# Cutting the last output columns into pieces of 384 and 128 instead of 256 and 256

**Trace summary.** The page is one execution under the profiler, slowest core; times in us unless marked ns, Lnnn a source line. Parts: engine busy times, 40 slices in busy tenths (PEclk is TensorE's granted clock), DMA queues, the critical chain, the costliest instruction groups (busy, mean ns, idle before and its releaser), DMA issues.

```text
span 1170.0 us, 13097 instructions
## 1 busy us (share of the span) xinstructions
PE 985.1 (84%) x5388; PEld 478.9 (41%) x5388; DVE 311.7 (27%) x689; ACT 133.2 (11%) x324; POOL 65.7 (6%) x40
## 2 busy tenths in 40 slices
PE   9999999967777677987999999999767767778866
PEld 8875653323213223342488766433132132232422
DVE  2365352201101101130354763522111111112203
ACT  2124010000000000000132221000000000000002
POOL 3100000000000000000082300000000000000000
PEclk9999999989879989988999999999899898799888
DMA  9925989999999999999993547899999999999996
GB/s 371 413 85 213 416 312 421 425 427 428 427 429 429 428 429 425 429 425 423 412 391 144 216 176 327 309 422 429 427 428 427 428 429 427 429 427 426 425 422 251
DMA packets 40162, 442.44 MB, mean 378 GB/s; under 512 B 4482, under 2 KB 4866, under 8 KB 13092
## 3 DMA queue, kind: packets, MB, share of 16 engines
q1 hardware_dynamic: 39956, 441.48, 90.5%
q10 hardware_dynamic: 144, 0.12, 0.0%
HBM read 440.53 MB, written 1.05 MB: 377 GB/s over the span
## 4 chain that ended last, share of the span: by engine, by line
PE 55%; DMA 36%; DVE 3%; SPq 3%; issue 2%; ACT 1%; DVEq 0%; POOL 0%; POOLq 0%
PE psum L1956 53%; DMA sb_weights<-moe_w_down 31%; DMA sb_weights<-moe_w_gate 5%; SPq L731 2%; SPq L737 1%; PE psum L2619 1%; DVE sb_weights L1815 1%; PE psum L2199 0%; DVE sb_hT L1203 0%; PE psum L2487 0%; DVE sb_x L1835 0%; ACT sb_weights L1100 0%; PE psum L1994 0%; DVE sb_small L1168 0%; PE psum L1967 0%
## 5 line engine op out<-in xcount | busy, mean ns | idle before, releaser
L1956 PE MATMUL psum<-sb_weights,sb_hT 128*32 128x512 f32 (+3 forms) x2312 | 422.5, 612 | 102.4 <-DMA sb_weights<-moe_w_gate 59.8
L1956 PE MATMUL psum<-sb_weights 128*32 128x512 f32 (+10 forms) x1784 | 351.8, 543 | 41.4 <-DMA sb_weights<-moe_w_down 35.3
L1956 PEld LDWEIGHTS psum<-sb_weights,sb_hT 128*32 128x32 f32 (+2 forms) x2312 | 140.4, 127 | 360.8 <-issue 278.5
L1956 PEld LDWEIGHTS psum<-sb_weights 128*32 128x32 f32 (+5 forms) x1784 | 143.2, 142 | 233.3 <-issue 186.0
L1828 DVE TENSOR_TENSOR sb_hn<-sb_hn,psum 128x512 f32<-128x512 f32 x72 | 49.4, 686 | 223.7 <-PE psum L1956 223.5
L1956 PE MATMUL psum<-sb_hT,sb_weights 128*128 128x256 f32 (+1 forms) x400 | 88.8, 380 | 0.6 <-DVE sb_hT L1203 0.5
L1956 PEld LDWEIGHTS psum<-sb_hT,sb_weights 128*128 128x128 f32 (+1 forms) x400 | 74.0, 187 | 12.8 <-issue 1.1
L1956 PE MATMUL psum<-sb_weights,sb_x 128*128 128x192 f32 (+2 forms) x448 | 72.1, 320 | 6.4 <-issue 5.7
L1956 PEld LDWEIGHTS psum<-sb_weights,sb_x 128*128 128x128 f32 x448 | 69.1, 203 | 11.1 <-issue 9.9
L1820 DVE COPY sb_weights<-psum 96x512 f32<-96x512 f32 (+1 forms) x20 | 13.7, 686 | 178.5 <-PE psum L1956 178.5
L1815 DVE TENSOR_TENSOR sb_weights<-sb_weights,psum 96x512 f32<-96x512 f32 (+1 forms) x22 | 15.0, 683 | 151.6 <-PE psum L1956 151.6
(11 more groups left out here) (230 smaller groups left out, 470.2 us busy)
## 6 DMA issues: line engine op xcount, KB each, us to landing
sb_weights<-moe_w_gate SPq DMA_DIRECT2D x58, 2048.0 KB, 24.6
sb_weights<-moe_w_down SPq DMA_DIRECT2D x58, 2048.0 KB, 27.0
sb_weights<-moe_w_up SPq DMA_DIRECT2D x48, 2048.0 KB, 27.1
sb_weights<-moe_w_up SPq DMA_DIRECT2D x22, 1024.0 KB, 19.8
sb_weights<-moe_w_gate SPq DMA_DIRECT2D x24, 512.0 KB, 7.1
sb_weights<-od_w_in_units SPq DMA_DIRECT2D x6, 2048.0 KB, 27.3
sb_weights<-ev_w_in_units SPq DMA_DIRECT2D x5, 2048.0 KB, 25.1
sb_weights<-moe_w_up SPq DMA_DIRECT2D x16, 512.0 KB, 10.4
```

The source lines that it names most:

```text
L1956: return nc.tensor.matmul(o, l, r, start=start, stop=stop, skip_group_check=True)
```

**Starting point.**

| | before |
|---|---|
| time, median of 3 runs | 1170.35 us (1170.03 to 1171.16) |
| time of the profiled execution | 1171.89 us |
| span in the profile | 1170.0 us |
| PE busy | 985.1 us (84%) |
| DVE busy | 311.7 us (27%) |
| ACT busy | 133.2 us (11%) |
| DMA | 442.44 MB, mean 378 GB/s |
| chain that ended last | PE 55%, DMA 36%, DVE 3% |

**Reference program.**

```python
for layer in range(DEPTH):
    h = rmsnorm(x, norm_mix[layer])
    mix = even_mixer(h, ...) if layer % 2 == 0 else odd_mixer(h, ...)   # ends in  ... @ w_out
    x = x + mix
    h = rmsnorm(x, norm_ffn[layer])
    x = x + hierarchical_moe(h, ...)

def hierarchical_moe(h, w_grp, b_grp, w_exp, b_exp, w_gate, w_up, w_down):
    grp_p = jax.nn.softmax((h @ w_grp + b_grp).astype(jnp.float32), axis=-1)
    g_w, g_idx = lax.top_k(grp_p, 1)
    exp_logits = (h @ w_exp + b_exp).reshape(b_, t_, N_GROUPS, EXP_PER_GROUP)
    sel = jnp.take_along_axis(exp_logits, g_idx[..., None], axis=2)[:, :, 0]
    e_w, e_idx = lax.top_k(jax.nn.softmax(sel, axis=-1), TOP_K_IN_GROUP)
    ...
    for e in range(N_EXPERTS):
        hid = jax.nn.silu(h @ w_gate[e]) * (h @ w_up[e])
        y = y + gates[..., e:e + 1] * (hid @ w_down[e])
```

**Patch.** The last two pieces are now three blocks (4 to 6, 384 columns) and one block (7, 128 columns). The adds, transposes, copies and sums of squares follow the new bounds. On PE the transposition of the last piece is put in front of the logits of tile 1's left half (which wait for nothing new), where it stood behind them. On DVE the copy of the last transposed piece is put in front of `ranked` and the first one-hot, where it stood behind them. The places of the rest, the logits of tile 0 between the two pieces among them, stay.

```diff
--- before.py
+++ after.py
@@ -574,6 +574,7 @@
             return u.rearrange("p (q f n) -> p f q n", q=4, f=FT)[:, :, q:q + n]
 
         QUARTER_OUT_BANKS = (7, 5)
+        LAST_BLOCKS = ((4, 7), (7, 8))
         QUARTER_TURN_BANKS = (1, 4)
 
         LAST_BANKS = (2, 3, 4)
@@ -885,15 +886,15 @@
                     total = sumsq[:, at:at + 1]
                     cols = slice(half * HALF, (half + 1) * HALF)
                     if n % 2 and k == 3:
-                        cols = slice(2 * QUARTER, 3 * QUARTER)
+                        cols = slice(LAST_BLOCKS[0][0] * P, LAST_BLOCKS[0][1] * P)
                     if n % 2 and k:
                         act.wait_ge(sumsq_done, stages(n) + k)
                     scrap = squared[:, 0:cols.stop - cols.start] if n % 2 else hn[:, t, cols]
                     nc.scalar.activation(scrap, x[:, t, cols], ACT.Square, accum_out=total).then_inc(sumsq_done, 1)
                     if n % 2 and k == 3:
-                        cols = slice(3 * QUARTER, D)
+                        cols = slice(LAST_BLOCKS[1][0] * P, D)
                         act.wait_ge(x_half, 5 * (n // 2) + 5)
-                        nc.scalar.activation(squared[:, QUARTER:HALF], x[:, t, cols], ACT.Square,
+                        nc.scalar.activation(squared[:, cols.start - HALF:HALF], x[:, t, cols], ACT.Square,
                                              accum_out=sumsq_last[:, n // 2:n // 2 + 1]).then_inc(sumsq_done, 1)
                     if n % 2 and half:
                         square_roots(n, t)
@@ -1393,8 +1394,10 @@
 
                 def add_quarter(q):
                     dve.wait_ge(out_psum, 5 * layer + 4 + q)
-                    xs = x[:, 1, (2 + q) * QUARTER:(3 + q) * QUARTER]
-                    nc.vector.tensor_tensor(xs, xs, psum[:, QUARTER_OUT_BANKS[q], 0:QUARTER], ALU.add).then_inc(x_half, 1)
+                    first, end = LAST_BLOCKS[q]
+                    xs = x[:, 1, first * P:end * P]
+                    nc.vector.tensor_tensor(xs, xs, psum[:, QUARTER_OUT_BANKS[q], 0:(end - first) * P], ALU.add
+                                            ).then_inc(x_half, 1)
 
                 def turned_half(t, r):
                     dve.wait_ge(hT_psum, stages(n) + OUT_ORDER.index((t, r)) + 1)
@@ -1403,9 +1406,10 @@
 
                 def turned_quarter(q):
                     dve.wait_ge(hT_psum, stages(n) + 4 + q)
-                    nc.vector.tensor_copy(x_blocks(1, 1)[:, 2 * q:2 * q + 2, :],
-                                          psum[:, QUARTER_TURN_BANKS[q], 0:QUARTER].rearrange("p (j t) -> p j t", j=2)
-                                          ).then_inc(hT_done, 1)
+                    first, end = LAST_BLOCKS[q]
+                    nc.vector.tensor_copy(x_blocks(1, 1)[:, first - 4:end - 4, :],
+                                          psum[:, QUARTER_TURN_BANKS[q], 0:(end - first) * P].rearrange(
+                                              "p (j t) -> p j t", j=end - first)).then_inc(hT_done, 1)
 
                 add_half(1, 0)
                 add_half(0, 0)
@@ -1419,11 +1423,11 @@
                 turned_quarter(0)
                 mean_square(n, 1)
                 add_quarter(1)
+                turned_quarter(1)
                 ranked(layer, 0)
                 chained(nc.vector.tensor_tensor(light_sel[:, 0], light_iota[:, 0], light_shape(rt_R, 0)[:, 0], ALU.is_equal))
                 nc.vector.tensor_scalar(sel[:, 0], sel[:, 0], inv_of(layer)[:, 0:1], None, ALU.mult
                                         ).then_inc(main.early_sel, 1)
-                turned_quarter(1)
                 inverse_root(n, 1)
 
             def mixer1():
@@ -2000,10 +2004,10 @@
                 pe.wait_ge(x_half, 5 * layer + 4 + q)
                 if q == 0:
                     pe.wait_ge(hT_done, stages(2 * layer + 1) + 2)
-                for i in range(2):
-                    b = 4 + 2 * q + i
-                    ins = nc.tensor.transpose(psum[:, QUARTER_TURN_BANKS[q], i * P:(i + 1) * P], x[:, 1, b * P:(b + 1) * P],
-                                              ident)
+                first, end = LAST_BLOCKS[q]
+                for b in range(first, end):
+                    ins = nc.tensor.transpose(psum[:, QUARTER_TURN_BANKS[q], (b - first) * P:(b - first + 1) * P],
+                                              x[:, 1, b * P:(b + 1) * P], ident)
                 ins.then_inc(hT_psum, 1)
 
             def keep_warm(*columns, bank=0):
@@ -2014,8 +2018,8 @@
             def logits(layer, t, r):
 
                 for b in range(4 * r, 4 * r + 4):
-                    if b == 4 * r or (t and b == 6):
-                        turned = 4 + (b == 6) if (t, r) == (1, 1) else OUT_ORDER.index((t, r)) + 1
+                    if b == 4 * r or (t and b == LAST_BLOCKS[1][0]):
+                        turned = 4 + (b == LAST_BLOCKS[1][0]) if (t, r) == (1, 1) else OUT_ORDER.index((t, r)) + 1
                         pe.wait_ge(hT_done, stages(2 * layer + 1) + turned)
                     ins = mm(psum[:, 2 + t, 0:36], x_blocks(t, r)[:, b % 4, :], wr[:, layer, b, :],
                              b == 0, b == KT - 1)
@@ -2142,8 +2146,9 @@
                                 turn_quarter(layer, 0)
                             else:
                                 turn_x(layer, 0, 1)
-                        ins = mm(psum[:, QUARTER_OUT_BANKS[q], 0:QUARTER], mixT[:, b, P:2 * P],
-                                 w[1][:, b, q * QUARTER:(q + 1) * QUARTER], at == 0, at == 7)
+                        first, end = LAST_BLOCKS[q]
+                        ins = mm(psum[:, QUARTER_OUT_BANKS[q], 0:(end - first) * P], mixT[:, b, P:2 * P],
+                                 w[1][:, b, (first - 4) * P:(end - 4) * P], at == 0, at == 7)
                     ins.then_inc(out_psum, 1)
 
             def mixer0():
@@ -2409,8 +2414,8 @@
                 mm(psum[:, 0, 0:32], before, rt_M[:, 0], True, True)
                 mm(psum[:, 0, 32:64], ones, rt_M[:, 0], True, False).then_inc(rank_psum, 1)
                 mm(psum[:, 2, 64:96], ones, rt_M[:, 0], True, False)
+                turn_quarter(layer, 1)
                 logits(layer, 1, 0)
-                turn_quarter(layer, 1)
                 logits(layer, 1, 1)
                 pe.wait_ge(main.early_sel, 2 * layer + 1)
                 for b in range(4):
```

**Outcome.** Change in run time: +0.34%.

The change made the kernel slower: 1175.34 us (median of 6 runs, 1174.08 to 1176.41) against 1170.55 us before beside it. The ratio is 1.0034 with a 95% interval from 1.0024 to 1.0044, which is 4.0 us (2.8 to 5.2) of 1170.55; the two medians by themselves lie 4.8 us apart. The profiled execution took 1176.07 us.

The account below looks back on a forecast made before the run. It took the routing passed between PE and DVE, with the experts starting behind it, as the bound. Later second choices and the second layer's clock summed to +0.6 to +2.3 us, likeliest +1.7: 1172.0 us, between 1169.9 and 1174.0.

Parts of the forecast that it names:

- The late choice: Routing, each layer: first choice on DVE moves from 142.84 to about 144.55, the second choice starts about 1.1 us late.
- The clock: Second layer's routing, PE at half clock: staying low loses 1.1 us there; if avoided, that layer gains about 0.5 us.
- The order: Before the second choice: tile 1's left logits no longer delay the last transposition; all sixteen logit records (1.87 us) follow it.
- One to one to the end: Later waits for weights: a delay of the routing counts one to one in the time, in each layer.
- The other side: Routing: second layer's clock fall avoided, last add earlier than counted in both, ending near 1169.5 us; over 0.2% faster: 0.06.

**Why the prediction was wrong.**

It forecast 1172.0 us, between 1169.9 and 1174.0, with a change of no more than 0.2% likeliest; the kernel took 1175.34 us, 0.34% (0.24 to 0.44) slower than before.

**Main cause.** The first of the last two pieces grew from 256 to 384 columns, and the logits of tile 0 stand behind it on PE; so DVE's first choice starts 1.7 us later, the last add behind it 1.4 us later, and the second choice 0.9 us later in each layer (0.96 and 0.88). The kernel before with nothing but DVE's first choice held back by 1.8 us lost as much as the change: ratio 1.0033 (1.0020 to 1.0046) against 1.0034. With the clock at full, PE began the gathers behind which the experts start 17.65 us after the transposition of tile 0's left half in the change, and 16.76 us after it in the kernel before: 0.89 us per layer, 1.8 of the 4.0 us. The rest goes with the clock of TensorE in the same stretch, which the late choice upsets; by an estimate further down the clock's part is the larger one.

**The late choice: right.** The prediction put the first choice at 144.55, the end of the last add at 148.3 and the second choice at 150.6. The trace has 144.81, 148.49 and 150.69, with the stage beginning 0.26 us later. The loss of 1.1 us per layer measured 0.96 and 0.88, and in the second layer, with the clock at half before and after, the gathers in front of the experts began 0.88 us later.

**The clock: the step that failed.** The prediction said that the second layer's fall of the clock either stays or is avoided, which gave +0.6 to +2.3 us. It put a new fall in the first layer, where the clock had been at 1.00, at nothing, and gave no reason. The late choice opens two waits on PE (0.47 us ahead of the first rank and 0.36 us ahead of the last transposition; PE busy 2.17 of 3.00 us instead of 2.85), and behind them the clock went to half: the gathers of tile 0 took 3.62 instead of 2.00 us, and the gathers in front of the experts began 19.24 us after the transposition of tile 0's left half, where the same delay without a fall gives 17.65. That is 1.6 us more. The prediction's reading that DVE's mask for the second choice sets the next step in the first layer failed with it: there DVE waited 1.84 us for PE. In a second profile of the change the fall lay in the first layer alone, lasted longer and cost 3.3 us. Added over both layers, these gathers began 3.4 and 3.5 us later in the two profiles than in the profile before, which has one fall itself; the spans differ by 4.0 and 3.6 us. That profile may not stand for most executions of the kernel before: it took 1171.89 us, a profile of the same kernel without a fall (four small compares filled a wait of DVE) took 1170.18 us, and the median of 1170.55 us lies nearer the second. As an estimate from these profiles, against an execution before without a fall the late choice costs 1.8 us and the falls 3.1 to 3.3 us, together about the 4.8 us between the medians.

**What shows the part of the clock.** With two matmuls of 384 columns put into the two waits, the second choice was as late (14.02 against 13.91 us), the clock stayed at 1.00 in both layers, and the ratio fell from 1.0034 to 1.0016 (1.0006 to 1.0025). The waits are no switch, though: in the kernel before, PE was busy 2.85 of 3.00 us at this place in both layers, and the clock fell behind it in the second and not in the first; and the change showed one layer with these waits and no fall. Five profiles in which PE waited for the first choice have six falls in their ten layers, each profile at least one; four in which it did not wait, or had its waits filled, have one fall in eight. That is why the falls are put down to the waits, but it is a count of few executions, and the intervals of the kernel with the two matmuls and of the change overlap a little (1.0025 against 1.0024, and 1.0019 in a repetition); so this part is made likely and not shown beyond doubt, and what decides a single fall stays open. The Trainium skill, in "TensorE: Matmul & The Clock Gate", Part 1: The HAM clock gate, says of the start of a kernel that the number of matmuls that run cold, at the lower clock, differs between runs of the same kernel. The start was not looked at here; in the middle of the kernel two profiles of the change differ in such a way, with falls in both layers in one and in the first alone in the other.

**The order: not priced rightly.** The prediction named as removed that the logits of tile 1's left half delay the last transposition. It counted that all sixteen logit records then stand behind the last add, but not that in the old order eight of them run while PE would otherwise wait for that add. The new order alone, with two pieces of 256 columns, made the second choice 0.21 us earlier and the time the same (0.9997, 0.9987 to 1.0006). With the late add it costs: the split into 384 and 128 columns without the new order had the second choice 0.43 and 0.30 us late and the ratio 1.0011 (0.9999 to 1.0022); with it 0.96 and 0.88 us late and 1.0034 (1.0024 to 1.0044). Two things moved behind an event that had become late: eight logit records on PE, and on DVE the rank and the one-hot, which had filled the wait for the last transposition. So the shorter last piece would have given back about half of the second choice's delay, and the new order took that back again. The prediction came near the right sum without telling these parts.

**One to one to the end: held in the change, not everywhere.** The prediction counted a delay of the routing fully in the time. In the change the gathers in front of the experts began 3.4 us later over both layers and the span grew by 4.0; the waits for weights behind them took none of it back. But with the pieces of 384 and 128 columns in the old order, and with the two matmuls put into the change, the profiled spans are 3.9 and 2.2 us longer than before, while these gathers began only 0.75 and 0.6 us later. In both, PE worked 11.47 us and not 6.34 us behind the last wait for weights; why is open.

**The other side.** The prediction's way to a faster kernel, near 1169.5 us, was that the second layer's fall is avoided and the last add comes earlier than counted. The last add ended 1.2 to 1.3 us later than before in both layers, about as counted (1.36), and no execution of the change came below 1173.46 us.

**What to carry to other kernels.**

When a piece of work is cut unevenly, look at what the other engine is to do with the first part: here a longer first piece held back a chain of some 2.6 us on VectorE that used to run under the second piece. Work that waits for nothing is best kept in front of an event that is late, not behind it: the new order was free with even pieces and cost about half a microsecond per layer behind the late add. Where two engines pass work to and fro, price the waits of TensorE twice, once for the wait and once for the chance that its clock is at half behind it; two filler matmuls in the waits went with half of the loss here.

**What the runs showed of the hardware that was not expected.**

TensorE's clock went from 2.4 to 1.2 GHz in the first layer of the change although PE's longest waits ahead of the fall were 0.47 and 0.36 us. In one profile of the change the half clock lasted from about 149 to 156 us in the first layer, with PE busy 2.00 of 2.00 us in the stretches inside it, where the first profile had it from about 150.5 to 154 us. The kernel before, with the same instructions in both layers, had the fall in the second layer only; the same kernel with four small compares on DVE, whose stage began 0.3 us earlier, had it in neither.
